# Row maxima one item later in two-map attention, and mLSTM key scaling moved from ScalarE to VectorE

### What does this kernel compute?

```python
def diff_attend(q, k, v, lam):
    ...
    def one_block(qblk):
        s = jnp.einsum('bqhcd,bkhcd->bhcqk', qblk, k32) * scale
        pr = jax.nn.softmax(s, axis=-1)
        pd = pr[:, :, 0] - lam * pr[:, :, 1]
        return jnp.einsum('bhqk,bkhe->bqhe', pd, v32)
    ...

def mlstm_chunkwise(q, k, v, i_pre, log_f, state):
    ...
    def step(carry, inp):
        C, n, m = carry
        ...
        s = jnp.einsum('bhld,bhsd->bhls', qc, kc) * w_intra
        num = w_inter[..., None] * jnp.einsum('bhld,bhde->bhle', qc, C) + jnp.einsum('bhls,bhse->bhle', s, vc)
        ...
        w_s = jnp.exp(log_w - m_new[..., None])
        decay = jnp.exp(b_last + m - m_new)
        C_new = decay[..., None, None] * C + jnp.einsum('bhs,bhsd,bhse->bhde', w_s, kc, vc)
```

### What does the change do?

In the two-map attention VectorE issues the row maxima of an item after the copy out and the normalizing of the same turn, as the one-map calls do, and not before them; the wait that guards the reuse of the statistics is on the copy out for both. In the mLSTM stage the three scalings of the key tiles leave ScalarE's list and stand in VectorE's, ahead of the two operations that prepare the gate matrix; the semaphore `m_act_k` and its waits are gone, since TensorE's wait on `m_dve_b` covers them.

```diff
@@ dve_max, attention
                 if i >= 3:
 
                     e.wait_ge(a_exp, ib + i - 2)
-                    e.wait_ge(a_out if C == 1 else a_probs, ib + i - 2)
+                    e.wait_ge(a_out, ib + i - 2)
@@ dve, attention
                 for s in range(-3, N + 1):
                     if 0 <= s + 3 < N and items[s + 3][1] == 0:
                         dve_qcopy(e, items[s + 3][0])
-                    if C == 2 and 0 <= s + 2 < N:
-                        dve_max(e, s + 2)
                     if 0 <= s - 1 < N:
                         dve_out(e, s - 1)
                     if 0 <= s + 1 < N:
                         dve_probs(e, s + 1)
-                    if C == 1 and 0 <= s + 2 < N:
+                    if 0 <= s + 2 < N:
                         dve_max(e, s + 2)
@@ m_pe
                 if i >= 2:
 
-                    e.wait_ge(m_act_k, i - 1)
                     e.wait_ge(m_dve_a, i - 1)
                     e.wait_ge(m_dve_b, i - 1)
...
-                e.wait_ge(m_act_k, i + 1)
                 e.wait_ge(m_dve_b, i + 1)
@@ m_act
-            def keys(i):
-                h, d = chain_of(i)
-                e.wait_ge(m_a, i + 1)
-                if i >= 2:
-                    e.wait_ge(m_b, i - 1)
-                for j in range(3):
-                    last = e.activation(kw[:, i % 2, j, :], banks[7 * (i % 2)][:, P * j:P * j + P], ACT.Copy,
-                                        scale=col[:, d, j, h:h + 1])
-                last.then_inc(m_act_k, 1)
-
...
                 if s + 1 < NCH:
                     a(s + 1)
-                    keys(s + 1)
@@ m_dve, a(i)
                 if i >= 2:
                     e.wait_ge(m_b, i - 1)
                     e.wait_ge(m_dve_b, i - 1)
+                for j in range(3):
+                    e.tensor_scalar(kw[:, i % 2, j, :], banks[7 * (i % 2)][:, P * j:P * j + P], col[:, d, j, h:h + 1], None, ALU.mult)
                 for j in range(2):
                     last = e.tensor_scalar(Em[:, i % 2, j, :], banks[1 + i % 2][:, 256 + P * j:256 + P * j + P], col[:, d, 3 + j, h:h + 1],
                                            0.0, ALU.subtract, ALU.max)
```

More of the change, by code:

```diff
@@ L284, in build @@
         m_dve_a = sem("m_dve_a")
-        m_act_k = sem("m_act_k")
         m_act_a = sem("m_act_a")
```

### What does the profiler show before the change?

How to read it: one execution, slowest core, us unless ns; L and a number is a source line. 1 busy time by engine, 2 the same in 40 slices (tenths; PEclk the granted TensorE clock), 3 DMA queues, 4 the chain that set the end, 5 groups by cost and what they waited for, 6 DMA issues and landing times. The chain is left out here.

```text
span 3310.7 us, 42566 instructions
## 1 busy us (share of the span) xinstructions
PE 3036.6 (92%) x16441; PEld 2523.7 (76%) x16441; DVE 2140.5 (65%) x3064; ACT 1268.1 (38%) x2059; POOL 186.8 (6%) x224
## 2 busy tenths in 40 slices
PE   5999889897889999999998998998999989998897
PEld 2587658786779999998887877786757878886666
DVE  5767645746767889886875779535834744674345
ACT  6631334424444444443334322214234224444243
POOL 1000000001011011010001000000010000000000
PEclk9999999998899999999998999998999999998999
DMA  8876224651567777767784556540512644681324
GB/s 265 270 247 233 67 88 155 222 191 33 182 220 236 263 238 230 248 226 256 262 273 143 179 159 199 180 144 14 182 61 77 208 138 134 211 284 51 115 85 151
DMA packets 255578, 589.25 MB, mean 178 GB/s; under 512 B 21977, under 2 KB 30401, under 8 KB 251024
## 3 DMA queue, kind: packets, MB, share of 16 engines
q1 hardware_dynamic: 246336, 546.64, 50.4%
q0 software_dynamic: 8640, 39.22, 3.3%
q10 hardware_dynamic: 400, 0.66, 0.1%
HBM read 571.72 MB, written 14.72 MB: 177 GB/s over the span
## 5 line engine op out<-in xcount | busy, mean ns | idle before, releaser
L2642 DVE TENSOR_TENSOR w_lo<-raw,w_hi 128x1024 fp32r<-128x1024 f32 (+1 forms) x732 | 886.5, 1226 | 429.9 <-ACT w_hi L2621 419.7
L2621 ACT ACTIVATE w_hi<-raw 128x1024 fp32r<-128x1024 f32 (+1 forms) x732 | 741.7, 1032 | 1065.3 <-PE bank L2692 560.6
L674 DVE SCALAR_TENSOR_TENSOR acc<-raw,sc_t,acc 128x1024 f32<-128x1024 f32 x480 | 604.0, 1286 | 37.1 <-DMA acc<-in_b_ada 31.2
L2700 PE MATMUL bank<-f_hT_hi,w_hi 128*128 128x256 f32 x1408 | 402.1, 286 | 13.8 <-DVE w_lo L2642 13.8
L2690 PE MATMUL bank<-w_hi,l_hT_hi 128*128 128x512 f32 (+1 forms) x1056 | 393.5, 373 | 21.8 <-DVE w_lo L2642 21.4
L2702 PE MATMUL bank<-f_hT_hi,w_lo 128*128 128x256 f32 x1408 | 399.8, 284 | 0.0
L2701 PE MATMUL bank<-f_hT_lo,w_hi 128*128 128x256 f32 x1408 | 399.7, 284 | 0.0
L2692 PE MATMUL bank<-w_hi,l_hT_lo 128*128 128x512 f32 (+1 forms) x1056 | 389.5, 369 | 0.0
L2691 PE MATMUL bank<-w_lo,l_hT_hi 128*128 128x512 f32 (+1 forms) x1056 | 389.5, 369 | 0.0
L2700 PEld LDWEIGHTS bank<-f_hT_hi,w_hi 128*128 128x128 f32 x1408 | 271.6, 193 | 18.1 <-DVE w_lo L2642 16.4
L2701 PEld LDWEIGHTS bank<-f_hT_lo,w_hi 128*128 128x128 f32 x1408 | 271.6, 193 | 0.0
(11 more groups left out here) (434 smaller groups left out, 4707.4 us busy)
## 6 DMA issues: line engine op xcount, KB each, us to landing
raw<-in_w_in SPq DMA_DIRECT2D x240, 512.0 KB, 4.8
raw<-in_w_mod SPq DMA_DIRECT2D x192, 512.0 KB, 5.1
raw<-in_w_ada SPq DMA_DIRECT2D x192, 512.0 KB, 4.6
raw<-in_w_up SPq DMA_DIRECT2D x176, 512.0 KB, 4.9
raw<-in_w_out SPq DMA_DIRECT2D x96, 512.0 KB, 4.8
raw<-in_w_down SPq DMA_DIRECT2D x88, 512.0 KB, 5.2
raw<-in_w_in SPq DMA_DIRECT2D x32, 288.0 KB, 3.2
raw<-in_w_ukv SPq DMA_DIRECT2D x16, 512.0 KB, 4.6
```

What stands on the lines that cost most here:

```text
L674: e.scalar_tensor_tensor(acc[a][:, :], raw[s % RAW_SLOTS][:, :], scalar, acc[a][:, :], ALU.mult, ALU.add).then_inc(fma_done, 1)
L2621: e.activation(slot(w_hi[u % SPLIT_SLOTS], g.width), slot(raw[s % RAW_SLOTS], g.width), ACT.Copy).then_inc(hi_ready, 1)
L2642: e.tensor_tensor(slot(w_lo[u % SPLIT_SLOTS], g.width), slot(raw[s % RAW_SLOTS], g.width), slot(w_hi[u % SPLIT_SLOTS], g.width).bitcast(F3 ...
L2700: e.matmul(o, hi[:, kk, c], xh[:, k, 0:n], start=first, stop=False)
```

### How fast was the old version?

| what | before |
|---|---|
| median of 3 runs | 3312.44 us (3306.9 to 3315.96) |
| the profiled execution's own time | 3312.44 us |
| its span in the profile | 3310.7 us |
| TensorE busy | 3036.6 us (92%) |
| VectorE busy | 2140.5 us (65%) |
| ScalarE busy | 1268.1 us (38%) |
| GpSimd busy | 186.8 us (6%) |
| granted TensorE clock, mean of the span | 0.958 |

### What was expected?

VectorE was taken to set the pace in the attention, busy 55.41 of 62 us. The attention's 19 us plus 3 us from the mLSTM stage made 22 us, so 3334 us, 8 times in 10 between 3323 and 3347.

### Did it help?

Slower: a run takes 0.59% more time than it did.

| what | before | after |
|---|---|---|
| median | 3308.53 us (5 runs, 3306.9 to 3315.96) | 3328.86 us (5 runs, 3324.26 to 3336.1) |
| ratio to before | | 1.0059, 95% interval 1.0041 to 1.0078 |
| the profiled execution's own time | 3312.44 us | 3333.35 us |
| its span in the profile | 3310.7 us | 3331.6 us |
| TensorE busy | 3036.6 us | 3042.3 us |

A forecast was written before the change was run, and what follows sets the result against it.

The forecast's parts named there:

- About 1.2 us of wait in each turn of the attention: Two-map attention: VectorE waits for the exponentials, 1.45 us, with only copy out, 0.28 us, meanwhile; about 1.2 us an item.
- Times 16, so 19 us: Two-map attention: the wait of about 1.2 us enters each of 16 items, about 19 us together.
- TensorE's lower clock as a risk upwards: Attention: an idler TensorE could drop its clock; 5.4 us an item would pass the 5.0 us turn, some 8 us more.
- The key scaling costs only where a weight split stands: mLSTM stage: three moved scalings, about 0.9 us, nearly fit VectorE's wait except in four weight-split turns, 3.5 us.
- The way to no slowdown, ScalarE holding the chains up: mLSTM stage: ScalarE's 0.88 us come off all 16 chains, 14 us, leaving +5 us, 3317 us; within 0.3%: 0.11.

### Why was the prediction right, and which of its terms were off?

**Slower by about 20 us.** The prediction said 3334 us, +22 us; measured were 3328.86 us against 3308.53 us, +20.3 us, ratio 1.0059 (1.0041 to 1.0078). It counted from 3312.44 us, the median of three runs before; 3.9 of the 5.1 us by which it lies too high are this start. The main cause is the order of VectorE's list in the two-map attention: an item's maxima now stand directly ahead of the copy out and the normalizing that needs the item's exponentials, so in each turn VectorE cannot go on before ScalarE is done: it idles for ScalarE ahead of 12 of the 16 normalizings, and in the other four turns its copy out waits for TensorE over the same time. With that half of the change alone the kernel took 3324.89 us against 3308.76 us, and the stage 87.53 us against 70.45 us before.

**About 1.2 us of wait in each turn of the attention.** The mechanism was right, and so was the size, the size in part by luck. The prediction took the latency of the exponentials, 1.45 us, less what VectorE still has to do meanwhile, the copy out of 0.28 us and in every second item the copy of the queries. The start of the last operation of the normalizing, first and last item, before:

```profile
380.46 0.75 DVE L1117 SCALAR_TENSOR_TENSOR b_P<-b_P,tiny 128x512 f32<-128x512 f32 x1
...
437.10 0.75 DVE L1117 SCALAR_TENSOR_TENSOR b_P<-b_P,tiny 128x512 f32<-128x512 f32 x1
```

and after:

```profile
377.21 0.75 DVE L1116 SCALAR_TENSOR_TENSOR b_P<-b_P,tiny 128x512 f32<-128x512 f32 x1
...
451.81 0.75 DVE L1116 SCALAR_TENSOR_TENSOR b_P<-b_P,tiny 128x512 f32<-128x512 f32 x1
```

These are 15 turns: 56.64 us before, 3.78 us each, and 74.60 us after, 4.97 us each, so +1.20 us a turn. The luck is in the copy of the queries: the prediction named it and did not subtract it. Taken off at its 0.41 us in every second item, it would have left about 0.96 us a turn, about 15 us. It takes off less, since it runs partly beside its neighbours in the list: VectorE idles 1.16 us in a turn without it and 0.99 us in a turn with it. A turn of before was 3.70 us without it and 3.87 us with it; after the change both take 4.95 to 4.98 us, so the one grew by 1.26 us and the other by 1.09 us.

That it is the latency, and not a longer list of work, is shown in two ways. VectorE does the same 168 operations in the stage, and its idle time goes from 13.2 to 28.8 us. And when the first map's exponentials could start before the second map's maximum was done, with the same work, the turn fell by 0.67 us and VectorE's wait in it from 1.52 to 0.85 us (both measured with the copy out behind the normalizing). The Trainium skill, PSUM — Partial Sum Buffer, section Engine vs sequencer instructions, says that the queues of ScalarE, VectorE and GpSimd are strictly first in, first out. The trace agrees: VectorE idles 0.99 us ahead of a normalizing while the next item's maxima, whose scores TensorE had finished 2.3 us before that wait began, stand behind it in the list.

**Times 16, so 19 us.** This term was too large: the stage grew by 16.83 us. There are 15 turns between 16 items, 18.0 us; and the first item gained, since the second item's maxima no longer stand ahead of its normalizing. From the first key copy to the first normalizing's last operation it took 8.07 us before and 7.12 us after, -0.95 us; the end of the stage came 0.2 us earlier after the last normalizing. 18.0 - 0.95 - 0.2 is 16.8 us.

**TensorE's lower clock as a risk upwards.** The prediction allowed for some 8 us more, should TensorE fall to its lower clock and need 5.4 us an item in a turn of 5.0 us; by these figures 16 items make 6.4 us and not 8. The granted clock in the stage did fall, from 0.92 to 0.82, and TensorE's busy time rose from 50.41 to 59.42 us, but of 87.28 us. It had almost no part in the length: one turn of 15 took 5.17 us, as the copy out's wait for TensorE ran past the exponentials there, and the others 4.95 to 4.98 us. The attention half alone had a clock of 0.86 and 4.95 to 4.97 us in every turn, and with the copy out moved behind the normalizing the copy out's wait for TensorE fell to 4.1 us from 8.6 us and the stage got longer, 92.74 us.

**The key scaling costs only where a weight split stands.** The prediction let the scalings fit into VectorE's wait for ScalarE in most turns and counted 0.9 us in the four turns where a weight split fills that wait. Right in its place, and slightly too large: 3.5 us were forecast. The stage took 96.65 us against 93.48 us, +3.17 us, and with that half alone 96.74 us. The four turns with a split account for 3.00 us (0.67 to 0.78 us each, for 0.86 us of added work), the other eleven for -0.3 us, and the first chain, where nothing is there yet to wait for, for 0.5 us. The size is less sure than the place: in four kernels with the scalings left on ScalarE the stage took 93.48 to 95.57 us and the four turns 24.11 to 25.90 us, against 96.65 and 96.74 us and 27.11 and 27.09 us in the two with the scalings on VectorE.

**The way to no slowdown, ScalarE holding the chains up.** The prediction's rival, with 14 us taken off because ScalarE has less to do, did not come about. ScalarE is busy 11.7 us less in the mLSTM stage and the stage is not shorter. What waited on ScalarE was `b_tot`, and `b_ti`, on which it waits, itself waits for TensorE's products of the new state.

The Trainium skill, Perfetto Trace Analysis, section Optimization Strategy, advises to look for the gaps on the engine that matters, find the semaphore that it waits for and make that dependency start sooner. The runs agree: the gap was VectorE's wait for the exponentials, and starting them map by map took 11.3 us off a stage of 92.74 us.

### What carries over to other kernels?

Where an engine's list is in order and two engines pass an item back and forth, count what stands in the first engine's list between its hand-over and the operation that needs the answer; if that is less than the other engine's latency and the first engine sets the pace, the difference is paid in each turn, however little work changes. Work moved onto the busier engine can be almost free where it lands in a wait of that engine, and is paid where something else fills the wait already, so the price is read turn by turn and not from busy sums. A wait that the trace lists need not set the pace: moving the copy out, which waited for TensorE 6 times in this stage, out of that wait made the stage longer.

### What was not expected of the hardware?

In the kernel whose maxima were handed over map by map, a one-map attention in the second block's first layer took 97.9 us instead of 86.7 us, though its work and TensorE's pattern were the same up to the middle. There TensorE had 10 us with 7.80 us of busy time, at a granted clock of 1.00; then the clock was 0.52 for 25 us in which TensorE was busy throughout. Before the change the same 10 us also had 7.80 us of busy time, and the clock stayed at 1.00 behind them. So equal busy time ahead went with either level, and the lower one lasted through 25 us of full work. In the two-map attention a clock of 0.82 or 0.86 gave the same length, 87.28 and 87.53 us, since VectorE sets the turn there; here, where TensorE is busy nearly throughout, the lower clock went with 11 us. Its cause stays open.
